# Projection stage of a streaming encoder layer: three row tiles per group of weights at the start, state rows by partition, another order of the first transfers

### What is the reference?

```python
h = rms(x, g_pre_mix)
z = h @ w_in                      # 1024 -> 3088 columns
q_g, k_g, v_g, r_g, a_g, q_d, k_d, v_d = jnp.split(z, SPLITS, axis=-1)
gate = log_sigmoid(a_g @ w_gate_up + b_gate) / GLA_TAU
S_new, o_g = gla_scan(S0, qg, kg, vg, gg)     # S0: zeros (prompt), state_gla (running streams)
o_g = rms(o_g, g_gla_out) * silu(r_g)
lam = exp(sum(lam_q1 * lam_k1)) - exp(sum(lam_q2 * lam_k2)) + lam_init
o_d = rms(diff_attend(qd, keys, vals, ..., lam, slopes), g_subln) * (1 - lam_init)
x = x + rms(concat(o_g, o_d) @ w_out, g_post_mix)
f = rms(x, g_pre_ffn)
x = x + rms(square(relu(f @ w_ff_up)) @ w_ff_down, g_post_ffn)
```

### Which lines change?

- The first three row tiles, and not two, go through each group of weights as it arrives; the loop begins with tile 3. Tile 2 gets its own buffer of transposed rows. The order of the steps among the weight groups is new.
- The state rows lie in memory by partition (`[128, 8, 128]`, rearranged on the host when the inputs are laid out), so each partition reads 4 x 512 bytes in one piece and not four pieces.
- The first transfers are issued in another order: row tile 0, its gain, the identity, weight group 0, row tile 1, and the small constants behind them or behind the weights. Tile 2's rows and the state rows now stand ahead of weight groups 2 to 5.
- The few operations that work out lambda move from the start into the loop (`LA`, `LB`, `LC`, at tiles 5 and 6).
- The bf16 copy of the new keys (`kb`) has two buffers.
- The cast of a weight group is split 8 : 5 : 3 over VectorE, ScalarE and GpSimd, before 7 : 5 : 4.

```diff
@@ -101,8 +101,8 @@
...
 
-CONST_GROUPS = [["gpre"], ["ident"], ["smask", "scm"], ["rm_s", "maskA_s", "ggla"],
-                ["maskA", "vsc", "ones2"], ["corr", "btab", "sbias", "nbias"], ["gpm"]]
+CONST_GROUPS = [["gpre"], ["ident"], ["scm"], ["rm_s", "maskA_s", "ggla"], ["maskA"],
+                ["vsc", "ones2", "smask"], ["corr", "btab", "sbias", "nbias"], ["gpm"]]
 CIDX = {nm: i for i, grp in enumerate(CONST_GROUPS) for nm in grp}
...
@@ -157,18 +157,25 @@
...
 
-    ev = [("XA", 0), ("XB", 0), ("WL", 0), ("T", 0), ("XA", 1), ("A", 0), ("QK", 0), ("C", 0), ("XB", 1), ("SC", 0), ("EX", 0),
-          ("T", 1), ("DB", 0), ("A", 1), ("WL", 1), ("QK", 1), ("KT", 0), ("C", 1), ("F", 0), ("SC", 1), ("EX", 1)]
-    ev += [("V", 0), ("WL", 2), ("V", 1)]
-    ev += [("WL", 3), ("R", 0), ("RA", 0), ("RB", 0), ("R", 1), ("RA", 1), ("WL", 4), ("RB", 1)]
-    ev += [("K2", 0), ("K2", 1), ("KV", 0), ("U", 0), ("U2", 0), ("O", 0), ("DB", 1), ("OM", 0), ("OR", 0), ("Q2", 0)]
-    ev += [("WL", 5), ("Q2", 1), ("OB", 0), ("KT", 1), ("F", 1), ("XA", 2), ("XB", 2), ("XA", 3), ("V2", 0), ("V2", 1), ("T", 2),
-           ("XB", 3)]
-    for i in range(2, NT + 1):
+    ev = [("XA", 0), ("XB", 0), ("WL", 0), ("T", 0), ("A", 0), ("QK", 0), ("C", 0), ("XA", 1), ("XB", 1), ("SC", 0), ("EX", 0),
+          ("T", 1), ("DB", 0), ("A", 1), ("KT", 0), ("QK", 1), ("C", 1), ("F", 0), ("SC", 1), ("EX", 1)]
+    ev += [("WL", 1), ("V", 0), ("V", 1), ("XA", 2), ("XB", 2), ("T", 2), ("A", 2), ("U", 0), ("U2", 0), ("O", 0), ("DB", 1)]
+    ev += [("WL", 2), ("R", 0), ("RA", 0), ("RB", 0), ("KT", 1), ("F", 1), ("OM", 0), ("OR", 0), ("R", 1), ("RA", 1), ("RB", 1),
+           ("V", 2), ("U", 1), ("O", 1), ("C", 2), ("SC", 2)]
+    ev += [("WL", 3), ("EX", 2), ("K2", 0), ("K2", 1), ("KV", 0), ("QK", 2), ("DB", 2), ("OB", 0), ("SA", 2), ("OM", 1), ("R", 2),
+           ("RA", 2), ("RB", 2), ("OR", 1)]
+    ev += [("WL", 4), ("Q2", 0), ("Q2", 1), ("K2", 2), ("OB", 1), ("KT", 2), ("F", 2), ("XA", 3), ("XB", 3)]
+    ev += [("WL", 5), ("V2", 0), ("V2", 1), ("TD", 3), ("XA", 4), ("XB", 4), ("Q2", 2), ("V2", 2), ("KD", 1)]
+    for i in range(3, NT + 1):
         j = i - 1
-        seq = [("TD", i + 1), ("A", i), ("XA", i + 2), ("QK", i), ("C", i), ("KD", j), ("SC", i), ("EX", i), ("V", i), ("U", j),
+        seq = [("A", i), ("XA", i + 2), ("QK", i), ("C", i), ("KD", j), ("SC", i), ("EX", i), ("V", i), ("U", j),
                ("O", j), ("DB", i), ("OM", j), ("XB", i + 2), ("SA", i), ("R", i), ("RA", i), ("OR", j), ("K2", i), ("RB", i),
                ("OB", j), ("Q2", i), ("KT", i), ("F", i), ("V2", i)]
+        seq.insert(0, ("TD", i + 1))
+        if i == 5:
+            seq += [("LA", 0), ("LB", 0)]
+        if i == 6:
+            seq.append(("LC", 0))
         if 8 <= i < 16:
...
@@ -482,7 +489,7 @@
...
     cv = din("cv", [4, PAST, 512])
-    sg = din("sg", [4, 2, 128, 128])
+    sg = din("sg", [128, 8, 128])
     win_d = din("win", [128, 8 * DW])
...
@@ -579,6 +586,7 @@
...
     hT = [at("hT%d" % i, [128, 8, 128]) for i in range(2)]
+    rows_of = [0, 1, 2] + [o % 2 for o in range(3, NT + 1)]
     Eg = at("Eg", [128, 512], F32)
...
@@ -592,7 +600,7 @@
...
     vf = [at("vf%d" % i, [128, 512], F32) for i in range(2)]
-    kb = at("kb", [128, 512])
+    kb = [at("kb%d" % i, [128, 512]) for i in range(2)]
     kTg = at("kTg", [128, 2, 128])
...
@@ -635,6 +643,7 @@
...
     wst[4] = at("wst4", [128, 4096], F32, where=w0)
+    hT.append(at("hT2", [128, 8, 128]))
     wst[5] = at("wst5", [128, 4096], F32, where=front_end)
...
@@ -1038,7 +1047,7 @@
...
         n = 8 * (WGRP[i][1] - WGRP[i][0])
-        a, z = {"dve": (0, 7), "act": (7, 12), "pool": (12, 16)}[e]
+        a, z = {"dve": (0, 8), "act": (8, 13), "pool": (13, 16)}[e]
         a, z = a * n // 16, z * n // 16
...
@@ -1642,11 +1653,11 @@
...
                 freed(pool, ("K2", o))
-                if o == 1:
+                if o == 2:
                     done(pool, ("KV", 0))
-                elif o >= 2:
-                    keys_landed(pool, o - 1)
-                pool.tensor_copy(kb[0:ntok(o), :], kf[o % 2][0:ntok(o), :]).then_inc(S["kb"], 1)
+                elif o >= 3:
+                    keys_landed(pool, o - 2)
+                pool.tensor_copy(kb[o % 2][0:ntok(o), :], kf[o % 2][0:ntok(o), :]).then_inc(S["kb"], 1)
             elif kind == "V2":
...
@@ -1743,43 +1754,52 @@
...
         load_x(0)
+        load_const("gpre")
+        load_const("ident")
+        load_w(0)
+        load_x(1)
         sp.dma_start(out=gu_in[:, :], in_=wgu_d).then_inc(S["gu"], 16)
         sp.dma_start(out=bg_in[:, :], in_=bg_d).then_inc(S["gu"], 16)
+        load_const("scm")
+        load_w(1)
+        for nm in CONST_GROUPS[3] + CONST_GROUPS[4]:
+            load_const(nm)
+        sp.wait_ge(S["xn"], 1)
+        load_x(2)
+        for i in range(2):
+            sp.dma_start(out=S32s[i][:, :, :], in_=sg[:, 4 * i:4 * i + 4, :]).then_inc(S["sgl"], 16)
+        load_w(2)
+        load_w(3)
+        load_w(4)
+        sp.wait_ge(S["win0"], 3)
+        load_w(5)
+        for nm in CONST_GROUPS[5]:
+            load_const(nm)
+        sp.wait_ge(S["xn"], 2)
+        load_x(3)
         sp.dma_start(out=lam_in[:, :], in_=lam_d).then_inc(S["lamin"], 16)
         sp.dma_start(out=gs_in[:, :], in_=gsub_d).then_inc(S["lamin"], 16)
-        for nm in [nm for grp in CONST_GROUPS[0:3] for nm in grp]:
-            load_const(nm)
-        load_w(0)
-        load_x(1)
-        for nm in CONST_GROUPS[3] + CONST_GROUPS[4]:
-            load_const(nm)
-        for i in range(1, 5):
-            load_w(i)
-        for i in range(2):
-            sp.dma_start(out=S32s[i][:, :, :], in_=sg[2 * i:2 * i + 2].rearrange("b p r c -> r (b p) c")).then_inc(S["sgl"], 16)
-        sp.wait_ge(S["win0"], 3)
-        load_w(5)
         for kind, o, k, last, _ in tl:
...
                 continue
-            if kind == "XB" and o + 2 <= NT:
+            if kind == "XB" and 2 <= o and o + 2 <= NT:
                 sp.wait_ge(S["xn"], o + 1)
...
                 if o == 6:
-                    for nm in CONST_GROUPS[5]:
+                    for nm in CONST_GROUPS[6]:
                         load_const(nm)
...
                 done(sp, ("V2", o - 2))
-                sp.dma_start_transpose(out=hT[o % 2][:, :, :], in_=xn[o % 2][:, :]).then_inc(S["ht%d" % (o % 2)], 16)
+                sp.dma_start_transpose(out=hT[rows_of[o]][:, :, :], in_=xn[o % 2][:, :]).then_inc(S["ht%d" % (o % 2)], 16)
...
@@ -1933,7 +1953,7 @@
-    m["sg"] = np.ascontiguousarray(I["state_gla"][0, 4 * c:4 * c + 4], f).reshape(4, 2, 128, 128)
+    m["sg"] = np.ascontiguousarray(np.asarray(I["state_gla"][0, 4 * c:4 * c + 4], f).reshape(8, 128, 128).transpose(1, 0, 2))
```

More of the change, by code:

```diff
@@ L786, in pe_prog @@
                     j = kc % 4
-                    ins = pe.matmul(bank[b][32 * j:32 * j + 32, 0:nt], lhsT=win(kc, 0, 32), rhs=hT[o % 2][:, kc, 0:nt],
+                    ins = pe.matmul(bank[b][32 * j:32 * j + 32, 0:nt], lhsT=win(kc, 0, 32), rhs=hT[rows_of[o]][:, kc, 0:nt],
                                     start=kc < 4, stop=kc >= 4, skip_group_check=True)
@@ L797, in pe_prog @@
                         ins = pe.matmul(bank[b][:, h * 128:h * 128 + nt], lhsT=win(kc, c0 + h * 128, c0 + (h + 1) * 128),
-                                        rhs=hT[o % 2][:, kc, 0:nt], start=kc == 0, stop=kc == 7, skip_group_check=True)
+                                        rhs=hT[rows_of[o]][:, kc, 0:nt], start=kc == 0, stop=kc == 7, skip_group_check=True)
                 full(ins, b)
@@ L805, in pe_prog @@
                 for kc in range(8):
-                    ins = pe.matmul(bank[b][0:nt, 0:c1 - c0], lhsT=hT[o % 2][:, kc, 0:nt], rhs=win(kc, c0, c1),
+                    ins = pe.matmul(bank[b][0:nt, 0:c1 - c0], lhsT=hT[rows_of[o]][:, kc, 0:nt], rhs=win(kc, c0, c1),
                                     start=kc == 0, stop=kc == 7, skip_group_check=True)
@@ L812, in pe_prog @@
                 if o == 0:
-                    pe.wait_ge(S["prep"], 1)
+                    pe.wait_ge(S["prep"], 2)
                 for p in range(2):
@@ L854, in pe_prog @@
                 for h in range(4):
-                    ins = pe.transpose(bkb[b][:, 4 + h, 0:nt], kb[0:nt, h * 128:(h + 1) * 128], ident[0:nt, 0:nt])
+                    ins = pe.transpose(bkb[b][:, 4 + h, 0:nt], kb[0][0:nt, h * 128:(h + 1) * 128], ident[0:nt, 0:nt])
                 full(ins, b)
@@ L1061, in act_prog @@
     def act_prog(act):
-        act.wait_ge(S["prep"], 3)
-        act.activation(out=lam_s[:, 2:4], in_=lam_s[:, 0:2], func=AF.Exp).then_inc(S["aprep"], 1)
+        act.wait_ge(S["prep"], 1)
         for kind, o, k, last, _ in tl:
@@ L1073, in act_prog @@
                 act.copy(out=out, in_=in_)._wait_ge(S["wl%d" % o], 16).then_inc(S["win%d" % o], 1)
+            elif kind == "LB":
+                act.activation(out=lam_s[:, 2:4], in_=lam_s[:, 0:2], func=AF.Exp)._wait_ge(S["prep"], 4).then_inc(S["aprep"], 1)
```

(28 more changed lines are left out.)

### Where does the old version spend its time?

How to read it: one execution, slowest core, us unless ns; L and a number is a source line. 1 busy time by engine, 2 the same in 40 slices (tenths; PEclk the granted TensorE clock), 3 DMA queues, 4 the chain that set the end, 5 groups by cost and what they waited for, 6 DMA issues and landing times.

```text
span 2080.3 us, 44581 instructions; the slowest of 8 cores (2068.6 to 2080.3 us)
## 1 busy us (share of the span) xinstructions
PE 1971.3 (95%) x16301; PEld 1089.5 (52%) x16542; DVE 979.4 (47%) x1827; ACT 1175.1 (56%) x2250; POOL 217.2 (10%) x302
## 2 busy tenths in 40 slices
PE   4999999999999999997988999999999999999998
PEld 2666666655656566564554444444444444444444
DVE  3666565555555666646454533333332424232322
ACT  3777777778888889886887323323232323232322
POOL 3333323230111011100000000000000000000000
PEclk9999999999999999999999999999999999999999
DMA  8568655461555665521559723130404040313111
GB/s 290 172 156 166 168 138 148 128 131 57 97 103 111 118 125 93 103 63 61 134 128 165 150 58 92 38 105 16 127 16 117 11 122 21 101 41 86 51 43 42
DMA packets 188833, 212.72 MB, mean 102 GB/s; under 512 B 126096, under 2 KB 146896, under 8 KB 187856
## 3 DMA queue, kind: packets, MB, share of 16 engines
q1 hardware_dynamic: 146768, 174.19, 29.6%
q0 software_dynamic: 41856, 35.66, 13.0%
HBM read 164.39 MB, written 60.49 MB: 108 GB/s over the span
## 4 chain that ended last, share of the span: by engine, by line
PE 87%; DVE 4%; issue 3%; ACT 2%; DMA 2%; SPq 1%; DVEq 0%; ACTq 0%
PE ps L1010 22%; PE ps L997 22%; PE ps L984 11%; PE ps L806 10%; PE ps L1029 7%; PE ps L797 5%; PE ps L899 5%; DMA s_S32s<-sg 2%; ACT s_PT L1058 2%; PE ps L1034 1%; DVE s_accS L1507 1%; PE ps L933 1%; PE ps L910 1%; DMA s_x1r<-x1s 0%; PE ps L889 0%
## 5 line engine op out<-in xcount | busy, mean ns | idle before, releaser
L1058 ACT ACTIVATE s_PT<-ps,s_k_btab 128x1024 bf16<-128x1024 f32 (+1 forms) x544 | 568.4, 1085 | 102.5 <-PE ps L1029 81.1
L997 PE MATMUL ps<-s_fT,s_Wup 128*128 128x512 bf16 (+1 forms) x2262 | 452.6, 359 | 5.8 <-DVE s_accS L1507 1.5
L1010 PE MATMUL ps<-s_Wdn,s_upT 128*128 128x512 bf16 (+1 forms) x2072 | 455.2, 379 | 2.1
L984 PE MATMUL ps<-s_KV,s_PT 128*128 128x130 bf16 x4224 | 340.5, 224 | 24.1 <-DVE s_accS L1507 20.2
L997 PEld LDWEIGHTS ps<-s_fT,s_Wup 128*128 128x128 bf16 x2304 | 209.1, 98 | 246.6 <-issue 6.1
L1010 PEld LDWEIGHTS ps<-s_Wdn,s_upT 128*128 128x128 bf16 (+1 forms) x2112 | 207.3, 98 | 248.2
L1213 ACT ACTIVATE s_rst<-ps 128x512 f32<-128x512 f32 (+1 forms) x288 | 158.6, 555 | 283.8 <-PE ps L997 276.3
L984 PEld LDWEIGHTS ps<-s_KV,s_PT 128*128 128x128 bf16 x4224 | 250.9, 99 | 129.5 <-issue 123.9
L1567 DVE TENSOR_TENSOR s_upT<-s_rst 128x512 bf16<-128x512 f32 (+1 forms) x288 | 182.8, 640 | 245.5 <-ACT s_rst L1213 244.5
L806 PE MATMUL ps<-s_Win,s_hT 128*128 128x512 bf16 (+1 forms) x992 | 231.1, 380 | 7.2 <-POOL s_Win L1624 1.6
L1227 ACT ACTIVATE s_rst<-ps 128x512 f32<-128x512 f32 (+1 forms) x66 | 39.4, 597 | 330.0 <-PE ps L1010 330.0
(11 more groups left out here) (167 smaller groups left out, 1701.8 us busy)
## 6 DMA issues: line engine op xcount, KB each, us to landing
s_xin<-xp SPq DMA_DIRECT2D x32, 512.0 KB, 4.7
s_x1r<-x1s SPq DMA_DIRECT2D x32, 512.0 KB, 5.3
s_xres<-x1s SPq DMA_DIRECT2D x32, 512.0 KB, 5.3
yp<-s_yf SPq DMA_DIRECT2D x32, 512.0 KB, 2.9
s_wst<-win SPq DMA_DIRECT2D x5, 2048.0 KB, 26.3
s_xre<-xp SPq DMA_DIRECT2D x19, 512.0 KB, 4.2
x1s<-s_xre SPq DMA_DIRECT2D x19, 512.0 KB, 4.0
kp<-s_kf SPq DMA_DIRECT2D x32, 256.0 KB, 5.6
```

What stands on the lines that cost most here:

```text
L984: ins = pe.matmul(bank[6 + qt][:, s * VW:(s + 1) * VW], lhsT=pt[:, s, q0:q0 + 128], rhs=Vat(h, 2 * m + t), start=m == 0 and t == 0 and s == 0,
L997: ins = pe.matmul(bank[b][:, 0:ntk], lhsT=Wup[:, kc, c_ * 128:(c_ + 1) * 128], rhs=fT[gp % 2][:, kc, 0:ntk], start=kc == 0, stop=kc == 7, ...
L1010: ins = pe.matmul(bank[b][0:nt, :], lhsT=upT[:, c_, kk * 128:kk * 128 + nt], rhs=Wdn[c_ // 8][:, c_ % 8, n * 512:(n + 1) * 512], start=c_ ...
L1058: act.activation(out=PT[n % NPT][:, :, 0:w], in_=ps[:, 2 + 2 * sl:4 + 2 * sl, 0:w], func=AF.Exp, bias=C["btab"][:, bi:bi + 1], scale=0.125 ...
```

### What were the times without the change?

| what | us |
|---|---|
| time, median of 3 runs (range) | 2076.99 (2075.54 to 2079.34) |
| the profiled execution's own time | 2081.83 |
| its span, slowest core | 2080.3 |
| spans of the 8 cores | 2068.6 to 2080.3 |
| PE busy (share of the span) | 1971.3 (95%) |
| ACT busy | 1175.1 (56%) |
| DVE busy | 979.4 (47%) |
| first transposing transfer of a tile, issue to landing | 4.9 |
| the two transfers of state rows, 256 KB each, issue to landing, median | 31.9 |

### What happened to the run time?

New time over old: 1.0138, so slower.

The changed kernel takes 2107.71 us (median of 4 runs; one of them, at 2297.94 us with four cores at a lower clock, is left out of the ratio). The kernel before took 2078.16 us beside it. The ratio is 1.0138, 95% interval 1.0119 to 1.0158: slower by some 29 us, where 2064 us was forecast. In the profiled execution (2108.44 us) the cores span 2095.8 to 2106.9 us.

A forecast was written before the change was run, and what follows sets the result against it. Transfers were taken to bound the start, PE the loop. Cast at 52, plus 3.5, about 1.5 and 4.9, starts tile 3 near 62 instead of 76.00 us: 14 us earlier, 13 kept, hence 2064 us, range 2057 to 2071.

The forecast's parts named there:

- Only the start of tile 3 counts, the rest shifts with it: Projection loop behind the first 65 us: runs at PE's pace, 11.99 us a tile, and shifts as much as tile 3's start.
- The sixth weight group is cast by 52 us: Start of the kernel, weight transfers: cast of the sixth group, from 56.74 us before, done by about 52 us.
- Tile 2's work goes into TensorE's 10.8 idle us: PE between 20.80 and 62.70 us: idle time takes tile 2's work, except two projections needing the last groups (3.5 us).
- The state rows by partition end the queue's hold, 5 us; weight group 0 comes 1 to 2 us earlier: First transfers: 20.19 us hold goes, about 5 us; group 0 behind three issues, not ten, 1 to 2 us.
- Tile 3 waits for its transposing transfer: Before tile 3's start: its transposing transfer, issued behind tile 1's last projection, must be waited for, 4.9 us.
- The way to the slower side: Start: three tiles' interleaved steps block one another, state rows still hold the queue; stage ends 5 us later, 2082 us; chance 0.04.

### Why was the prediction wrong?

The forecast was 2064 us, 13 us faster; measured were 2107.71 against 2078.16 us, 29.6 us slower. The main cause is the place of the weight casts in the new list of events. Moved ahead alone, all else as changed, they brought the kernel from 2107.71 to 2084.66 us, some 23 of the 29.6 us; and in the kernel before, moving them back to stand right ahead of their first use cost 16 us (2094.91 against 2078.70 us, one run).

- *Only the start of tile 3 counts, the rest shifts with it.* Held. Tile 3 started at 103.5 to 105.9 us instead of 74.5 to 76.5, and the loop behind it ran at 11.92 us a tile in both kernels (the forecast's 11.99 takes the start of tile 3 0.07 us late). The delay of 27 to 31 us is the loss in time. One round was longer, 12.6 us for tile 6: ScalarE there waits for VectorE's part of lambda, which moved into the loop and which the forecast put at nothing. It costs 0.7 us in every kernel that has it there.
- *The sixth weight group is cast by 52 us.* This is the step that failed. It counted when the weights land and took the cast to follow at once. The landing was nearly right: with the old list of events behind the new transfers the sixth group was there at 53.5 us on the profiled core. But the new list puts each cast behind steps that wait for TensorE and for one another (the copies of V and, behind them in ScalarE's queue, tile 2's norm; tile 0's state update and output), and TensorE's next step waits for that cast. The third group was there at 34.75 us; ScalarE and VectorE cast it at 52.35 and 52.83 us, the sixth at 90.7 to 92.1 us. TensorE's waits for casts behind the first grew from 3.7 to 22.7 us. The diff showed it: `WL` 1 stood before QK of tile 1, and now behind its whole gate chain. By the Trainium skill, page "TensorE: Matmul & The Clock Gate", section "Architectural detail: the array is 16× 32×32, not 1× 128×128", VectorE and ScalarE are strict FIFO: each takes its instructions in order. The trace agrees: VectorE was idle for 9.84 us up to 44.19 us, with the third group's weights at hand from 34.75 us on, and cast none of them.
- *Tile 2's work goes into TensorE's 10.8 idle us.* Wrong as used. Idle time can be filled only with work that is ready, and tile 2's was behind the same casts. Even with the casts ahead tile 3 started at 80.6 to 82.7 us, later than before, and the kernel took 2084.66 us, ratio 1.0031. Tile 2's norm moved ahead too gave 2087.02 us: TensorE's wait of 5.25 us ahead of tile 2's transpose became one of 6.82 us for the state rows.
- *The state rows by partition end the queue's hold, 5 us; weight group 0 comes 1 to 2 us earlier.* The hold went: in the changed kernel the longest issue of a weight group took 3.5 us, not 20.19. The landings showed it with another size: GpSimd had the first group at 16.2 instead of 18.7 us and the sixth at 53.5 instead of 56.8 us on the profiled cores, 2.4 and 1.7 us earlier in the median of all eight. It was worth nothing: with the old list of events and all other parts of the change the time was 2079.40 us, ratio 1.0006 (0.9993 to 1.0018). The forecast looked at the last group alone. Tile 2's rows and the state rows now go ahead of the third to sixth group: GpSimd took up the third to fifth 1.0 to 1.8 us later in the median (no run changed this order alone); VectorE took up tile 0's state at 52.14 instead of 50.49 us and came to the sixth cast at 58.80 us, not 57.06.
- *Tile 3 waits for its transposing transfer.* Held. In the kernel with the casts ahead TensorE stood 2.87 us for it, and the 32 matmuls behind the wait took 3.49 instead of 1.96 us. Together that is 4.4 of the 6.2 us by which tile 4 starts late on the profiled core. No run took this wait away, so its part of the 6 us that stay with the casts ahead is argued from the trace and not shown by experiment, and so is lambda's 0.7 us.
- *The clock.* It was not in the sum. TensorE's projections of 512 columns took 29.9 instead of 22.3 us, at a granted clock of 0.59 to 0.75 from 30 to 70 us (between its levels of 1.2 and 2.4 GHz), each stretch behind an idle TensorE. Filler matmuls in the waits brought tile 3 about 7 us forward. So the clock's own part is some 7 us, as far as the fillers gave it back; it follows the waits and goes with them: with the casts ahead the same projections took 22.2 us.
- *The way to the slower side*, dependent steps in a fixed order that block one another, was what happened, but it was priced at 2082 us and given a chance of 0.04. Its price was 5 us, for a stage that the state rows still hold. Here the state rows no longer stood in the chain; waits for casts, which pass from engine to engine, grew by 19.0 us instead.

### What carries over to other kernels?

When work is reordered in a list that every engine follows in order, ask of each step that others need (a cast, a copy that frees a buffer) what stands ahead of it on its own engine, and what that waits for; the time at which its data land is only a lower bound. A step is well placed where its data have just landed: behind steps that wait for the engine that is to use it, that engine waits in turn (22.7 us here), ahead of its data it holds the queue (5.27 us here). Idle time in a summary is room only for work that is ready, and a gain in transfers shows only if the engine that takes them up is free.

### What did the runs show of the hardware?

- Two cores ran at a lower clock long after short extra work. With 122 filler matmuls of 256 columns before 90 us, cores 0 and 1 ran at a granted clock of 0.81 from about 75 to 235 us and then at 1.00 again. Their mean over the run is 0.975; that of the other six is 0.989 to 0.993. These two cores took 2120.2 and 2118.0 us against 2089.6 to 2093.4 us. In three of four runs one pair of neighbouring cores was slow (0 and 1 twice, 2 and 3 once); in the fourth none was, at 2098.05 us. In no run of the other kernels was a pair of cores low by itself. That the fillers bring it about rests on these four runs; no run varied their number or place. The Trainium skill, page "TensorE: Matmul & The Clock Gate", section "Seeing it yourself", tells of a peak-current limiter that takes the whole die to 13/16 of the clock (0.8125). The level agrees with the 0.81 seen here; the extent does not, as cores 2 and 3 of the same die stood at 1.00 from 100 to 260 us.
- A block of 16 projection matmuls, 8 of them with 64 rows and 8 with 128, took 3.7 us when TensorE had been busy and 5.4 to 6.6 us behind waits of 4.8 to 6.4 us, at a granted clock of 0.50 in the first microseconds. These waits were paid a second time in part.
